# Token transposes and their block folded into the index stage, page gathers and the state load started earlier, and the last query tile's index scores split by keys

## What was changed

The block of token transposes is gone. Its work moves into the index block, as 13 "turns" through one PSUM bank, placed in slots between the pieces of the eight iterations (four slots in each); the index weights alone are turned first, in five small transposes. The scores of prompt tiles 3 and 4 are dealt out singly over the same slots. Tile 4 (528 keys) is scored in two parts, the 16 meta keys of all heads in two small units and 512 keys per head, so that its scores alternate between two PSUM banks as those of the other tiles do. The page indices are computed, and the first eight index-key gathers issued, in the block that updates the states; the state itself is loaded during the scan. The head norms sum their squares into 8 rows, take root and reciprocal once on these 8 rows, and spread the result by matmuls. In layer 1 the first group of latent gathers (four of latents, four of rope keys) is issued in the prompt's attention block. The stores of keys and values are waited for one block later.

```diff
+        raw_at = nc.sbuf_base
         raw = sb("raw", [P, NRAW, KT, P])
+        w_flat = nc.alloc_sbuf_tensor_at("w_flat", [P, 2 * NSPLIT * KT * P], F32, offset=nc.sbuf_base)
...
+        pt_in, pg_idx = sem("pt_in"), sem("pg_idx")
+        SAMPLE_WIDTH = sum(n for _, n in SAMPLE_COLS)
+        NKX = 8
+        G = PAST // (4 * P)
+        kx_sem = [sem(f"kx_in{i}") for i in range(NKX)]
+        kx = raw[:, 0:2].rearrange("p a k n -> p (a k n)").rearrange("p (i n) -> p i n", i=NKX)
+        pages = nc.alloc_sbuf_tensor_at("pages", [P, NS * NPAGES], I32, offset=raw_at + 2 * 4 * D)
+        page_f = raw[:, 3].rearrange("p k n -> p (k n)")
+        page_flat, page_own = page_f[:, 0:NS * NPAGES], page_f[:, NS * NPAGES:2 * NS * NPAGES]
+        page_row = page_f[:, 2 * NS * NPAGES:2 * NS * NPAGES + NS * G]
+        pcol, of8 = raw[:, 4, 0, 0:2], raw[:, 4, 0, 8:17]
+        Sd = raw[:, 6:8].rearrange("p a k n -> p (a k n)").rearrange("p (b m v) -> p b m v", b=NS, m=4)
+
+        def fetch_keys(pool, i):
+            src = d["cache_b_kidx"][0].rearrange("n (r s) e -> (n r) (s e)", s=4)
+            it, j, g2 = i // 8, (i // 2) % 4, i % 2
+            b, g = 4 * (it // 4) + j, 2 * (it % 4) + g2
+            pool.indirect_dma_start(kx[:, i % NKX], None, src,
+                                    bass.IndirectOffsetOnAxis(ap=page_idx[:, G * b + g:G * b + g + 1], axis=0))\
+                .then_inc(kx_sem[i % NKX], 16)
+
...
+                    for par in range(2):
+                        rp = slice(64 * par, 64 * par + 64)
+                        sp.dma_start(Sd[rp].rearrange("k b m v -> k (b m) v"),
+                                     d["state_a_ssm"][0].rearrange("b (m r) k v -> r k (b m) v", r=2)[par]).then_inc(g_st, 16)
+                    sp.dma_start(pages[:, :], d["page_table"].rearrange("b n -> (b n)").partition_broadcast(P)).then_inc(pt_in, 16)
+                    sp.dma_start(pcol, d["dconst"][:, 0:2]).then_inc(pt_in, 16)
+                    sp.dma_start(of8, d["dconst"][:, SAMPLE_WIDTH - 9:SAMPLE_WIDTH]).then_inc(pt_in, 16)
                     sp.wait_ge(bias_stored, 16)
...
+
+                @block.gpsimd
+                def _(pool):
+                    pool.wait_ge(pg_idx, 6)
+                    for i in range(NKX):
+                        fetch_keys(pool, i)
 
                 @block.tensor
...
                                 mm = nc.tensor.matmul(PS[i][:, 512 * s:512 * s + 512], cst["blk"],
                                                       flat(x, i)[:, 512 * s:512 * s + 512], start=True, stop=True)
                         mm.then_inc(g_dp, 1)
+                    pe.wait_ge(g_dd, 4)
                     for a in range(4):
                         pe.wait_ge(gn_sq, a + 1)
-                        if a == 0:
-                            pe.wait_ge(g_dd, 4)
-                        if a >= 2:
-                            pe.wait_ge(gn_std, a - 1)
                         for s in range(2):
-                            mm = nc.tensor.matmul(PS[a % 2][:, 512 * s:512 * s + HALF], cst["blk"],
-                                                  oT[:, 4 + a % 2, s * HALF:(s + 1) * HALF], start=True, stop=True)
+                            mm = nc.tensor.matmul(PS[0][0:8, 512 * s:512 * s + HALF], cst["pick"][:, 38 - 2 * a:46 - 2 * a],
+                                                  oT[:, 4 + a, s * HALF:(s + 1) * HALF], start=a == 0, stop=a == 3)
+                    mm.then_inc(gn_ps, 1)
+                    pe.wait_ge(gn_std, 2)
+                    for a in range(4):
+                        for s in range(2):
+                            mm = nc.tensor.matmul(PS[a][:, 512 * s:512 * s + HALF], sel_h[0:8, 8 + a, :],
+                                                  gsum[:, s * HALF:(s + 1) * HALF], start=True, stop=True)
                         mm.then_inc(gn_ps, 1)
 
                 @block.scalar
...
-                        if a >= 2:
-                            act.wait_ge(gn_ps, a - 1)
-                        nc.scalar.activation(oT[:, 4 + a % 2], oT[:, a], ACT.Square).then_inc(gn_sq, 1)
-                        act.wait_ge(gn_ps, a + 1)
-                        if a >= 2:
-                            act.wait_ge(gn_done, a - 1)
-                        nc.scalar.activation(halves(oT[:, 6 + a % 2]), job_psum(a), ACT.Sqrt, scale=1.0 / DH,
-                                             bias=vec[:, EPSC:EPSC + 1]).then_inc(gn_std, 1)
+                        nc.scalar.activation(oT[:, 4 + a], oT[:, a], ACT.Square).then_inc(gn_sq, 1)
+                    act.wait_ge(gn_ps, 1)
+                    nc.scalar.activation(halves(gsum), halves(PS[0][0:8, :])[:, :, :HALF], ACT.Sqrt, scale=1.0 / DH,
+                                         bias=vec[0:8, EPSC:EPSC + 1]).then_inc(gn_std, 1)
 
                 @block.vector
...
                     tt(Dd, Dd, Td, ALU.subtract).then_inc(g_dd, 1)
+                    dve.wait_ge(pt_in, 48)
+                    pv = pages[:, :].rearrange("p (c q) -> p c q", q=4)
+                    for q in range(4):
+                        r = slice(32 * q, 32 * q + 32)
+                        nc.vector.tensor_copy(page_row[r, :], pv[r, :, q]).then_inc(pg_idx, 1)
+                    dve.wait_ge(pg_idx, 4)
+                    nc.vector.tensor_scalar(page_row, page_row, 32.0, pcol[:, 0:1], ALU.mult, ALU.add).then_inc(pg_idx, 1)
+                    dve.wait_ge(pg_idx, 5)
+                    nc.vector.tensor_copy(page_idx[:, :], page_row).then_inc(pg_idx, 1)
                     dve.wait_ge(g_dp, 2)
                     for i in range(2):
                         ps = PS[i][:, :].rearrange("p (b m v) -> p b m v", b=4, m=4)
...
                     tt(Sd, Sd, Dd, ALU.add).then_inc(s_out, 1)
                     dve.wait_ge(s_out, 1)
                     tt(Td, Sd, qc, ALU.mult).then_inc(g_dd, 1)
+                    by8 = NS * NPAGES // 8
+                    link(dve, nc.vector.tensor_copy(page_flat, pages[:, :]))
+                    link(dve, tt(page_own.rearrange("p (c q) -> p c q", q=8), page_flat.rearrange("p (c q) -> p c q", q=8),
+                                 of8[:, 0:8].unsqueeze(1).to_broadcast([P, by8, 8]), ALU.mult))
+                    link(dve, nc.vector.tensor_reduce(page_flat[:, 0:by8], page_own.rearrange("p (c q) -> p c q", q=8), AXX, ALU.add))
+                    link(dve, nc.vector.tensor_scalar(page_own[:, 0:by8], page_flat[:, 0:by8], 16.0, of8[:, 8:9], ALU.mult, ALU.add))
+                    nc.vector.tensor_copy(page_idx8[:, :], page_own[:, 0:by8])
                     dve.wait_ge(g_dp, 3)
                     for i in range(2):
                         ps = PS[i][:, :].rearrange("p (b m v) -> p b m v", b=4, m=4)
...
                     for a in range(4):
-                        dve.wait_ge(gn_std, a + 1)
-                        r = oT[:, 6 + a % 2]
-                        link(dve, nc.vector.reciprocal(r, r))
-                        link(dve, nc.vector.scalar_tensor_tensor(oT[:, a], oT[:, a], vec[:, GN:GN + 1], r, ALU.mult, ALU.mult))
-                        tt(oT[:, a], oT[:, a], gateT[:, a], ALU.mult).then_inc(gn_done, 1)
+                        dve.wait_ge(gn_sq, a + 1)
+                        nc.vector.scalar_tensor_tensor(oT[:, a], oT[:, a], vec[:, GN:GN + 1], gateT[:, a], ALU.mult, ALU.mult)\
+                            .then_inc(gn_done, 1)
+                    dve.wait_ge(gn_std, 1)
+                    nc.vector.reciprocal(gsum, gsum).then_inc(gn_std, 1)
+                    dve.wait_ge(gn_done, 4)
+                    for a in range(4):
+                        dve.wait_ge(gn_ps, a + 2)
+                        tt(halves(oT[:, a]), halves(oT[:, a]), halves(PS[a][:, :])[:, :, :HALF], ALU.mult).then_inc(gn_done, 1)
         G0.close()
...
 
-        with ExitStack() as scope:
-            ktok, kitok = sb("ktok", [P, NT + 1, H * DH], scope=scope), sb("kitok", [P, NT + 1, DH], scope=scope)
-            with nc.Block() as block:
-                @block.sync
-                def _(sp):
...
-                        store(sp, pr[0:META], src[:META, 0])
-                        store(sp, s, src[:NS, NT])
-                    sp.wait_ge(out_done, 16 * outs[0])
-
-                @block.tensor
-                def _(pe):
-                    for t in range(NT + 1):
-                        c, e = span_of(t)
-                        n = e - c
-                        if t:
-                            pe.wait_ge(tk_out, 4 * t)
-                        for a in range(4):
-                            nc.tensor.transpose(PS[0][:n, P * a:P * a + P], kbT[:, a, c:c + n], cst["ident"])
...
+            band_in, wi_ps, wi_got = sem("band_in"), sem("wi_ps"), sem("wi_got")
+
+            ktok = w_flat[:, 0:(NT + 1) * H * DH].rearrange("p (t n) -> p t n", t=NT + 1)
+            kitok = w_flat[:, (NT + 1) * H * DH:(NT + 1) * (H * DH + DH)].rearrange("p (t n) -> p t n", t=NT + 1)
```

(217 more changed lines are left out.)

73 lines of the change are left out of this document (9 added, 64 removed).

## The program it belongs to

```python
# d_model 1024, 8 heads of 64, page size 128, 32 pages per sample; all float32
out_a = rmsnorm(o_a, gnorm) * silu(gate)                    # per head of the DeltaNet

def gdn_step(s, xs):                                        # the 8 sample tokens
    q, k, v, g, beta = xs
    s = s * jnp.exp(g)[..., None, None]
    delta = (v - jnp.einsum('bhk,bhkv->bhv', k, s)) * beta[..., None]
    s = s + jnp.einsum('bhk,bhv->bhkv', k, delta)
    return s, jnp.einsum('bhk,bhkv->bhv', q, s)

def index_scores(qi, wi, ki):
    s = jax.nn.relu(jnp.einsum('bthd,bsd->bths', qi, ki).astype(jnp.float32) * D_IDX ** -0.5)
    return jnp.einsum('bths,bth->bts', s, wi.astype(jnp.float32) * H_IDX ** -0.5)

# prompt: causal scores of 528 rows, the best 128 keys of each; then softmax over those
# samples: scores over the gathered cache_b_kidx pages (4096 keys + 1), the best 256 keys
# k_b, v_b and ki (token-major) are outputs, for the prompt and for the samples

def mla_core(q_lat, q_pe, c, kpe, visible):                 # layer 1, cached pages of c and kpe gathered
    logits = (jnp.einsum('bthc,bsc->bhts', q_lat, c) + jnp.einsum('bthr,bsr->bhts', q_pe, kpe)).astype(jnp.float32) * MLA_SCALE
    logits = jnp.where(visible[None, None], logits, -jnp.inf)
    p = jax.nn.softmax(logits, axis=-1).astype(c.dtype)
    return jnp.einsum('bhts,bsc->bthc', p, c)
```

## Where the time went without the edit

| what | value |
|---|---|
| median of three runs | 2519.04 us (2518.84 to 2523.54) |
| the profiled execution | 2521.99 us, span 2520.2 us |
| PE, DVE, ACT, POOL busy | 2041.2, 1101.9, 642.5, 270.3 us |
| mean granted TensorE clock | 0.845 |
| DVE idle before the first sample-state product, released by the DMA of the state | 7.54 us, to 643.38 |
| head norms: first square (ACT) to last gate product (DVE) | 679.22 to 702.92 |
| first to last copy of the token transposes (ACT) | 705.51 to 725.47 |
| granted clock, 679 to 703 and 703 to 741 | 0.50 and 0.50 |
| TensorE's idle time before the first index score, 734.98 | 10.71 us |
| one reciprocal of 128x536 in the head norms (DVE) | 3.50 us |
| sixteen rounds of max and replace of tile 3 (400 keys), DVE | 800.46 to 820.97 |
| ScalarE's first row in the samples' latent attention | 1855.04 |
| last tile's relus (ACT), one each | 3.01 us, 818.46 to 839.55 |

### Its profile

The page is one execution under the profiler, slowest core; times in us unless marked ns, Lnnn a source line. Parts: engine busy times, 40 slices in busy tenths (PEclk is TensorE's granted clock), DMA queues, the critical chain, the costliest instruction groups (busy, mean ns, idle before and its releaser), DMA issues. The chain is left out here.

```text
span 2520.2 us, 36519 instructions
## 1 busy us (share of the span) xinstructions
PE 2041.2 (81%) x15454; PEld 1758.6 (70%) x15454; DVE 1101.9 (44%) x1775; ACT 642.5 (25%) x1117; POOL 270.3 (11%) x258
## 2 busy tenths in 40 slices
PE   4999688878438766446999999977668879999998
PEld 3999477777224433225999999963346659999998
DVE  2631243343537655653534435452323336444443
ACT  3432311111123222102322213232323333222223
POOL 0000000000016100041101101100023212110111
PEclk8999787788556556557999999988879989999999
DMA  5331220000133200032233233300034552332320
GB/s 161 71 92 34 29 26 1 1 1 2 35 108 90 74 17 0 0 110 70 82 93 89 86 92 85 83 11 1 0 151 169 208 160 77 92 89 86 92 84 35
DMA packets 236918, 175.42 MB, mean 70 GB/s; under 512 B 36156, under 2 KB 222289, under 8 KB 232564
## 3 DMA queue, kind: packets, MB, share of 16 engines
q1 hardware_dynamic: 224468, 117.98, 17.7%
q0 software_dynamic: 11776, 54.54, 6.1%
q10 hardware_dynamic: 544, 1.03, 0.1%
HBM read 163.97 MB, written 9.65 MB: 69 GB/s over the span
## 5 line engine op out<-in xcount | busy, mean ns | idle before, releaser
L278 ACT ACTIVATE w_hi<-raw 128x1024 fp32r<-128x1024 f32 (+1 forms) x192 | 198.7, 1036 | 672.1 <-PE ps L304 672.1
L283 DVE TENSOR_TENSOR w_lo<-raw,w_hi 128x1024 fp32r<-128x1024 f32 (+1 forms) x192 | 274.5, 1431 | 150.5 <-ACT w_hi L278 150.3
L304 PE MATMUL ps<-x_hi,w_hi 128*128 128x268 f32 x1280 | 265.8, 289 | 20.8 <-DVE w_lo L283 20.8
L304 PE MATMUL ps<-x_lo,w_hi 128*128 128x268 f32 x1280 | 263.8, 288 | 0.0
L304 PE MATMUL ps<-x_hi,w_lo 128*128 128x268 f32 x1280 | 263.4, 287 | 0.0
L304 PE MATMUL ps<-xn_hi,w_hi 128*128 128x268 f32 x1168 | 240.7, 287 | 2.6 <-PEq L2022 1.9
L304 PE MATMUL ps<-xn_lo,w_hi 128*128 128x268 f32 x1168 | 239.1, 286 | 0.0
L304 PE MATMUL ps<-xn_hi,w_lo 128*128 128x268 f32 x1168 | 238.7, 286 | 0.0
L304 PEld LDWEIGHTS ps<-x_hi,w_hi 128*128 128x128 f32 x1280 | 201.6, 190 | 21.0 <-issue 21.0
L304 PEld LDWEIGHTS ps<-x_lo,w_hi 128*128 128x128 f32 x1280 | 202.1, 190 | 0.0
L304 PEld LDWEIGHTS ps<-x_hi,w_lo 128*128 128x128 f32 x1280 | 200.9, 190 | 0.0
(11 more groups left out here) (545 smaller groups left out, 3283.9 us busy)
## 6 DMA issues: line engine op xcount, KB each, us to landing
raw<-in_w_up SPq DMA_DIRECT2D x64, 512.0 KB, 4.1
raw<-in_w_down SPq DMA_DIRECT2D x64, 512.0 KB, 4.0
raw<-in_w_in_ab SPq DMA_DIRECT2D x32, 512.0 KB, 4.0
raw<-in_w_out_ab SPq DMA_DIRECT2D x8, 512.0 KB, 7.3
raw<-in_w_out_c SPq DMA_DIRECT2D x8, 512.0 KB, 7.8
bias_rows<-oT SPq DMA_DIRECT2D x1, 3136.0 KB
band<-bias_rows SPq DMA_DIRECT2D x8, 320.0 KB, 6.5
raw<-in_w_in_c SPq DMA_DIRECT2D x5, 512.0 KB, 3.9
```

The costliest lines, as they stand in the source:

```text
L278: nc.scalar.activation(w_hi[:, n % NSPLIT, :nk], raw[:, n % NRAW, :nk], ACT.Copy).then_inc(hi_done, 1)
L283: nc.vector.tensor_tensor(w_lo[:, n % NSPLIT, :nk], raw[:, n % NRAW, :nk], w_hi[:, n % NSPLIT, :nk].bitcast(F32), ALU.subtract).then_inc(s ...
L304: mm = nc.tensor.matmul(PS[n % 2][:, 512 * s:512 * s + HALF], w, x[:, k, s * HALF:(s + 1) * HALF], start=a, stop=b)
```

## Timing with the edit

Run time went down by 2.4%.

The changed kernel takes 2463.65 us (median of 8 runs, 2447.65 to 2469.92) against 2521.99 us before (8 runs, 2518.84 to 2526.57). The ratio is 0.976, with a 95% interval of 0.9733 to 0.9787: faster by 58 us. The profiled execution took 2465.37 us, its span is 2463.6 us and its mean granted TensorE clock 0.857 (before 0.845).

The account below looks back on a forecast made before the run. Where the change acts, order was taken to bound the kernel, not any engine: stages wait for the block ahead, first gathers or serial hand-overs. Terms of 31 + 22 + 8 + 12 = 73 us gave 2446 us, range 2428 to 2466.

Parts of the forecast that it names:

- this term: Transposes' block ahead of the index block: first index relu at about 705 instead of 735.83, some 31 us saved.
- State update and head norms: Third term, 8 us: some 5 of 7.54 us waited for the state, 3 from one reciprocal in place of four.
- The index block: the step that failed: Second term: the index block lasts 110 us instead of 134, ending near 815, entered as about 22 us saved.
- eight iterations of 11 to 12 us: Index block: the count behind its 110 us, after some 18 us of start.
- run nearly unbroken: Index block: VectorE, busy for 93 of 134 us, hardly waits once gathers have landed and two PSUM banks serve.
- Its last sixteen rounds: End of the index block: the last tile's rounds on VectorE take 25 us, from about 785.
- The samples' latent attention: Fourth term: first exponential 25 us after the block's start; gathers started earlier should save 12 us.
- The contention feared for the prompt's latent attention: Part of the slower case: early latents contend there, index block grows over 70 us, 2530 us; slower by over 0.2%: 0.02.

## Afterwards

### Why the time came out inside the forecast, and which steps were off

**The main cause.** The kernel became 58 us faster (2521.99 to 2463.65 us, ratio 0.976, 0.9733 to 0.9787), and 31 us of that come from one thing: the separate block of token transposes, with its wait for the stores, no longer stands between the head norms and the index block. From the last head product to the first index relu it was 32.9 us before and is 1.7 us now. With that block alone put back into the changed kernel, its early gathers and all else kept, these became 33.1 us again and the kernel took 2498.0 us, 28.2 us less than the kernel before on the same chip instead of 58.3. The forecast of 31 us for this term was right, and so was its reason, a pass of transposes and a wait: the pass held TensorE busy for 14.2 of 22.6 us at a granted clock of 0.50, and TensorE was idle for 10.7 us behind it, while the stores moved.

**State update and head norms.** Forecast 8 us, measured 8.8. The parts were shifted: 3.3 us came from the state being loaded ahead (forecast 5), 5.3 us from the norms (forecast 3), whose stretch from the first square to the last product fell from 23.7 to 18.4 us. Both are read from the traces; no run put either back alone.

**The index block: the step that failed.** The forecast was that it would shorten by 22 us, to 110 us from start to end, on the count of eight iterations of 11 to 12 us behind 18 us of start. (From 134 us to 110 are 24 us; the sum entered 22.) It took 125.1 us from its first relu on, only 8.8 us less than before. The count mis-sized an iteration that holds prompt scores: four of them took 15.6, 16.2, 17.0 and 17.2 us. TensorE was busy in every one of these 66.0 us, at a granted clock of 0.50. Its pieces explain the size: at that level an iteration has twice 1.97 us for key transposes, 1.92 for the samples' scores, 3.57 for the weighted sums (1.95 at the high level) and four heads of the prompt at 1.70 to 2.07 each, some 16 to 18 us together by these rows, which overlap a little. The two small units for the 16 meta keys cost 1.89 us each. VectorE, which was forecast to run nearly unbroken, waited for relus up to 4.74 us at a time. Its last sixteen rounds took 25 us, as forecast, but began 99 us behind the first relu instead of 80. So in this stretch TensorE at its low level is the bound, not the first gathers: issuing the first eight key gathers in the index block again left the stage, which is 126.8 us from the last head product on, at 127.3 us. The 8.8 us that were gained came with fewer gaps: TensorE was busy for 99.9 of 133.9 us before and for 113.8 of 125.1 after, the transposes included. Which part of the change gave them was not tried alone.

**Where 110 us was reached.** In two variants the same stage did take less than 110 us: 108.4 us with tiles 3 and 4 scored in one go each and tile 4 still split, and 108.8 us with the scores dealt out as in the changed kernel but tile 4 whole. Their mean granted clocks in the stage were 0.72 and 0.74 instead of 0.59. The forecast named the low clock, but its 11 to 12 us an iteration were not built up from the pieces at that clock. Executions of the one changed kernel, 2447.65 to 2469.92 us, follow their mean granted clock, 0.864 down to 0.852. Only the one of 2465.37 us was traced, so whether the fastest of them had a shorter index block is not shown.

The Trainium skill, "TensorE: Matmul & The Clock Gate", section "What's actually happening", says that "the default state is throttled, and activity releases the throttle". The trace does not agree in this stretch: 66.0 us of unbroken work ran at 0.50, and 22.2 us of work in 25 us ran at 1.00 in the variant with dealt-out scores and the whole tile. The measurement decides. A forecast by that sentence would have had the iterations with prompt scores at full clock, and so in less than the 66.0 us that they took.

**Dealing out and splitting the scores.** These were expected to let VectorE run on. Scoring tiles 3 and 4 in one go again, and tile 4 whole, gave 2455.8 us, in one go but split 2449.7 us, dealt out but whole 2455.6 us, against 2463.7 us with both: no gain from this half of the change can be seen. Against the kernel before on the same chip the three variants gained 70.5, 73.0 and 67.2 us and the changed kernel 58.3, with ratio intervals that overlap (0.9651 to 0.9756 in one go but split, 0.9733 to 0.9787 for the changed kernel). In the traces the block took 117.0, 106.8 and 107.1 us from its first relu on against 125.1, and in none of the three was TensorE busy without a break for as long as 66 us. So dealing out and splitting together may cost some 10 us by way of the clock, but with one trace of each kernel that is not shown. In one go and whole, tile 4 leaves TensorE idle for 0.70 us ahead of seven heads, 4.9 us in all, and saves the two meta units, 3.8 us.

**The samples' latent attention.** Forecast 12 us, measured 6.2: the first exponential came 8.5 us sooner after the stage's start, and the 15 steps behind gave 2.3 us back. With the first group of gathers put back alone, these stretches took 196.0 us against 191.4, so the early start is worth 4.6 us. The mechanism was right, its size was half. The term failed because it took 12 of the 25 us for a wait that earlier gathers would end: TensorE had waited for gathers for only 4.2 us of them (2.47 + 0.45 + 0.62 + 0.62). These waits went, and about as much again came from the clock: in the two windows ahead of the first exponential (12 and 13 us before, 7 and 10 after) it read 0.62 and 0.56 before and 0.76 and 0.83 after, and the step's largest group of score matmuls took 3.37 us before and 1.93 after. With the first group of gathers late again the clock was 0.52 and 0.55 there. The rest is the chain of transposes, copies and scores of one step. It took 16.5 us, not the 12 to 13 that saving 12 us of 25 asked for. The 2.3 us behind it are within what these steps scatter by: they took 171.4 to 175.1 us in the six kernels with the early start.

**The sum.** 31 + 22 + 8 + 12 = 73 us was forecast. In the traces it was 31.2 + 8.8 + 8.8 + 6.2 = 55 us, with 0.8 us lost and 2.6 us gained in stretches that did not change. The measured 2463.65 us lies in the range of 2428 to 2466, 2.4 us from its slow end, for the reason that the index term was 13 us too large and the samples' term 6 us. Three of the eight runs lie above 2466, so that the median lies inside is in part luck. The contention feared for the prompt's latent attention did not come: the long stretch that holds it took 986.1 us with the early gathers against 985.3 us before.

### What to carry to other kernels

A short block whose work could fill another's gaps costs its own length, its barrier and the wait for its stores: here 31 us for some 14 us of TensorE's work at a clock of 0.50. When work is moved into another stage, count each engine there piece by piece at the clock that the rows of that stage show, and ask which engine has no gap left. A rearrangement worth a few microseconds can't be told from a clock that moves by itself between runs: lay the times beside the granted clock, of the changed stage too, before believing them. And before a forecast takes a stage's start for a wait, add up what the engine there really waits: here it was 4.2 of 25 us.

### What the runs showed of the hardware

TensorE can be busy without a break for 66 us and be granted 0.50 all the while.

The time at which the clock falls is no property of the order of work alone. With the very same code in the index block, it was at 1.00 from 10 to 20 us behind the last head product and at 0.50 from 30 us on, until the last prompt scores were done, in one kernel (stage 126.8 us). In another, which differs only in gathers that are issued more than 800 us behind this block, it was at 1.00 from 23 to 35 us behind that product and at 0.50 from 40 us on (stage 122.3 us). With the scores dealt out in the same way but tile 4 whole it was at 1.00 from 25 to 50 us behind it (stage 108.8 us). What sets it stays open.

The granted clock goes with the scatter: in the prompt's latent attention the same matmuls took 150.0 us at 0.77 and 159.7 us at 0.72.

Two kernels with different orders in the index block and equal mean clock (0.864) took 2447.65 and 2447.21 us. The clock of that block is part of the mean, so this does not say that the order leaves the clock alone.
